# Neighbourhood attention: a pair's inverse softmax sums written broadcast by VectorE and turned by four transposes

**Profile.** How to read it: one execution, slowest core, us unless ns; L and a number is a source line. 1 busy time by engine, 2 the same in 40 slices (tenths; PEclk the granted TensorE clock), 3 DMA queues, 4 the chain that set the end, 5 groups by cost and what they waited for, 6 DMA issues and landing times.

```text
span 1258.8 us, 17082 instructions
## 1 busy us (share of the span) xinstructions
PE 1172.2 (93%) x5884; PEld 945.2 (75%) x5884; DVE 851.3 (68%) x1001; ACT 745.6 (59%) x947; POOL 247.5 (20%) x245
## 2 busy tenths in 40 slices
PE   5999999897899999999799998998978999999997
PEld 4878766586678888888678885667866788888885
DVE  4332166544698889888853324887446988898887
ACT  4333276525287878887443434786252888778872
POOL 3502565001110111000500071321001101111003
PEclk9999999898799999999989999999967999999999
DMA  9633143076499999998705140100845999999985
GB/s 297 182 107 125 67 119 88 1 269 219 161 352 373 390 389 391 394 384 332 269 17 200 67 147 31 45 29 1 317 151 180 343 388 394 386 391 393 383 309 201
DMA packets 131028, 292.24 MB, mean 232 GB/s; under 512 B 14376, under 2 KB 20664, under 8 KB 130976
## 3 DMA queue, kind: packets, MB, share of 16 engines
q1 hardware_dynamic: 113552, 253.57, 56.1%
q0 software_dynamic: 7072, 17.34, 4.3%
q10 hardware_dynamic: 10352, 20.63, 4.2%
HBM read 278.37 MB, written 21.52 MB: 238 GB/s over the span
## 4 chain that ended last, share of the span: by engine, by line
PE 82%; DVE 7%; issue 3%; ACT 3%; DMA 3%; POOLq 0%; DVEq 0%; POOL 0%; SPq 0%; ACTq 0%
PE psum L1785 28%; PE psum L2116 26%; PE psum L2141 11%; PE psum L2101 2%; PE psum L1973 2%; PE psum L1909 2%; PE psum L1805 1%; PE psum L1812 1%; PE psum L1881 1%; PE psum L1759 1%; PE psum L1989 1%; DVE ring_rounded L1503 1%; PE psum L1893 1%; PE psum L1980 1%; DMA ring<-y_rows,slot_of 1%
## 5 line engine op out<-in xcount | busy, mean ns | idle before, releaser
L2116 PE MATMUL psum<-ring_rounded,work_rounded 128*128 128x512 f32 x512 | 201.0, 393 | 0.0
L1785 PE MATMUL psum<-work_rounded,hT_rounded 128*128 128x512 f32 x448 | 176.4, 394 | 2.2 <-DVE ring_rounded L1252 2.2
L1785 PE MATMUL psum<-ring_rounded,hT_rounded 128*128 128x512 f32 x448 | 171.4, 394 | 0.0
L1785 PE MATMUL psum<-work_rounded,h_rounded 128*128 128x512 f32 x416 | 163.0, 392 | 0.0
L2141 PE MATMUL psum<-down_hi_rounded,work_rounded 128*128 128x512 f32 x480 | 156.7, 397 | 0.0
L1503 DVE TENSOR_TENSOR ring_rounded<-ring,down_hi_rounded 128x2048 fp32r<-128x2048 f32 x60 | 134.8, 2288 | 31.1 <-ACT down_hi_rounded L1124 31.1
L1503 DVE TENSOR_TENSOR ring_rounded<-ring,h_rounded 128x2048 fp32r<-128x2048 f32 x64 | 143.8, 2286 | 0.7 <-ACT h_rounded L1124 0.7
L1252 DVE TENSOR_TENSOR ring_rounded<-ring,work_rounded 128x2048 fp32r<-128x2048 f32 x28 | 64.2, 2293 | 117.8 <-ACT work_rounded L873 117.8
L1503 DVE TENSOR_TENSOR ring_rounded<-ring,hT_rounded 128x2048 fp32r<-128x2048 f32 x64 | 143.7, 2284 | 0.0
L1124 ACT ACTIVATE h_rounded<-ring 128x2048 fp32r<-128x2048 f32 x64 | 119.1, 1917 | 5.2 <-DMA h_rows<-h 5.2
L1124 ACT ACTIVATE hT_rounded<-ring 128x2048 fp32r<-128x2048 f32 x64 | 118.7, 1905 | 0.0
(11 more groups left out here) (208 smaller groups left out, 2141.2 us busy)
## 6 DMA issues: line engine op xcount, KB each, us to landing
ring<-in_moe_w_gate SPq DMA_DIRECT2D x64, 1024.0 KB, 9.6
ring<-in_moe_w_up SPq DMA_DIRECT2D x64, 1024.0 KB, 11.0
ring<-in_moe_w_down SPq DMA_DIRECT2D x64, 1024.0 KB, 11.9
y_rows<-work ACTq DMA_DIRECT2D x28, 512.0 KB, 6.9
ring<-in_na_w_qkv SPq DMA_DIRECT2D x12, 1024.0 KB, 9.1
ring<-in_diff_w_qkv SPq DMA_DIRECT2D x12, 1024.0 KB, 7.4
ring<-in_na_w_o SPq DMA_DIRECT2D x4, 1024.0 KB, 6.1
h_rows<-h ACTq DMA_DIRECT2D x8, 512.0 KB, 5.2
```

What stands on the lines that cost most here:

```text
L1785: ins = pe.matmul(bank(b0 + t), rounded(l), rounded(r[:, k, :]), start=b == 0 and k == 0 and n == 0, stop=b == 1 and k == 3 and n == 2)
L2116: ins = pe.matmul(bank(to), rounded(l[:, k, :]), rounded(r), start=k == 0 and n == 0, stop=k == KD - 1 and n == 2)
```

**Starting point.**

| what | value |
|---|---|
| profiled execution, device time | 1260.63 us |
| its span | 1258.8 us |
| granted TensorE clock, mean | 0.966 |
| PE busy | 1172.2 us (93%) |
| DVE busy | 851.3 us (68%) |
| ACT busy | 745.6 us (59%) |
| layer 0's attention, from the first to the last turned sums | 171.4 to 248.8 us |
| the eight products that turn a pair's sums (L1920), chain of waits from 160 to 262 us | 8.0% |

**Task.**

```python
def one_row(r):
    ...
    s = (jnp.einsum('bqhd,bkqwhd->bhqkw', q_r, k_win).astype(jnp.float32) * scale
         + bias.astype(jnp.float32)[None])
    p = jax.nn.softmax(s.reshape(b, NA_HEADS, GRID_W, kh * WIN_COLS), axis=-1)
    p = p.reshape(s.shape).astype(v.dtype)
    return jnp.einsum('bhqkw,bkqwhd->bqhd', p, v_win)
```

**Modification.** VectorE writes the reciprocals of a pair's sums into a 128 x 4 x 128 tile, each of the 8 sums of a partition repeated over 64 columns, in one instruction that reads the sums through a broadcast. TensorE turns this tile by four 128 x 128 transposes instead of eight products of a broadcast weight with the identity. The tile `o_sb` was so far used only for two small products in the setup and by layer 1; the old tile `rsum` is dropped. `P` is 128, `TT` 4, `HD` 64.

```diff
-        rsum = cut(TT, 2)
...
                     def over_sums(j, m):
 
                         dve.wait_ge(exp_ready, j * 8 + 8)
-                        dve.reciprocal(rsum, sums_of[m]).then_inc(rsum_ready, 1)
+                        dve.reciprocal(o_sb[:].rearrange("p t (n d) -> p t n d", n=2),
+                                       sums_of[m].unsqueeze(3).to_broadcast([P, TT, 2, HD])).then_inc(rsum_ready, 1)
...
                         pe.wait_ge(kT_ready, copied)
                         pe.wait_ge(rsum_ready, j + 1)
-                        for t in range(TT):
-                            for n in range(2):
-                                ins = pe.matmul(psum[n * HD:(n + 1) * HD, 0, t * P:(t + 1) * P],
-                                                rsum[:, t, n:n + 1].to_broadcast([P, HD]), ident, start=True, stop=True)
-                        ins.then_inc(rsum_turned, 1)
+                        four_tiles(0, o_sb).then_inc(rsum_turned, 1)
```

**Outcome.** The edit hardly moved the run time (+0.48%).

The changed kernel takes 1267.46 us in the median of 6 runs (1265.52 to 1271.01), the kernel before 1261.53 us in the median of 6 (1258.82 to 1264.87). The ratio is 1.0048 with a 95% interval of 1.0032 to 1.0065: slower by about half a per cent, 5.9 us. The profiled execution took 1267.39 us, its span is 1265.6 us.

The account below looks back on a forecast made before the run. The prediction took a 10.6 us step, its chain mostly over TensorE, as the bound; the longer reciprocal's 1.1 us delay less 0.43 us saved gave some 0.6 us, seven steps 4.3 us: 1266.2 us, between 1258 and 1277.

Parts of the forecast that it names:

- That a reciprocal costs more per element than other VectorE work: VectorE, each pair's reciprocal: growing from 8 to 512 elements of a partition at 5.3 ns an element makes about 2.9 us.
- The rival, that a long reciprocal runs at the 0.75 us of another VectorE instruction over 512 elements: VectorE's reciprocal: nothing is pushed back, each pair keeps 0.4 us, kernel 1258.5 us; no separate chance given.
- What it pushes back: VectorE's queue: 0.38 us idle absorbs part, the other 2.3 us delay the copy of k; turning starts about 1.1 us later.
- What the transposes save: TensorE, turning the sums: four transposes take 0.66 us against 1.09 us for eight products, about 0.43 us less a step.
- The sum: Whole kernel: ScalarE's copy some 0.6 us late a step, seven steps give 4.3 us, total 1266.2 us.
- seven equal steps: Attention steps: each of seven loses some 0.6 us, 4.3 us together.
- the last reciprocal would hide under the last product with V: End of the attention: the last pair's reciprocal hides under the last product with V, so only seven steps count.

**Why the prediction was right, and which terms were off.**

**The cause.** The kernel is 5.9 us slower because one VectorE instruction per pair grew from 0.19 to 3.34 us, and VectorE runs its queue in order: the scores of tiles 2 and 3 and the copy of the next pair's k stand behind it, and TensorE turns the sums only after that copy, as both use the same bank of PSUM. In the changed kernel TensorE idles 1.34 us for the copy before the turning in six of the seven steps. Shown by taking the long reciprocal away: with the reciprocal of 8 elements back, followed by a 0.43 us copy that spreads it over 64 columns, and the four transposes kept, the kernel took 1257.44 us against 1262.49 us before (ratio 0.9948 to 0.9992). With the long reciprocal kept and eight products put back it took 1273.26 us (ratio 1.0057 to 1.017).

**That a reciprocal costs more per element than other VectorE work.** Forecast from reciprocals of 2, 4 and 8 elements (161, 178 and 193 ns), 5.3 ns an element, 2.9 us for 512. This was the term that decided the sign, and it was right in kind and 13% short in size, 0.44 us: it took 3.34 us, which is (3342 - 193) / 504 = 6.2 ns an element. The difference between 4 and 8 elements alone, 3.8 ns, would have given 2.1 us and no loss. The rival, that a long reciprocal runs at the 0.75 us of another VectorE instruction over 512 elements, is out. The Trainium skill, VectorE: DVE Perf Modes, section "First, the fixed hardware budget", says that reciprocal is an iterative division with a repeat count of 8. That it is a slower operation than a copy agrees with the traces (3.34 us against means of 0.48 and 0.54 us for 512 elements). If the repeat count meant eight clocks for each element, the 0.96 GHz of the same page's section "Specifications" would make an estimate of 4.3 us; the measurement is 3.34 us, so that reading does not hold here.

**What it pushes back.** The prediction let 0.38 us of VectorE's idle time absorb part of the growth and pushed the rest on to the copy of k, 2.3 us late, and the turning, 1.1 us late. The trace has, counted from the same scores of tile 1, the copy of k 2.63 us later and the turning 1.42 us later. That is the longer reciprocal, 0.44 us over its forecast, less some 0.1 us more of absorbed idle time than was forecast.

**What the transposes save.** Forecast 0.43 us a step, from 1.09 and 0.66 us. Behind a wait of TensorE this held: with the long reciprocal in both kernels the products cost 0.45 us a step more than the transposes. Where TensorE comes to the turning without a pause, as with the short reciprocal, it is 0.59 us a step. The 0.66 us was the recorded length of four transposes whose weight loads started together with them; in the kernel with the short reciprocal the loads start 0.11 us ahead, the record is 0.60 us, and it overlaps the matmuls before it. In the chain of waits the four transposes then take 0.45 us, the eight products of the kernel before 1.05 us.

**The sum.** Forecast 0.6 us a step over seven steps, 4.3 us, 1266.2 us; its own 1.1 us less 0.43 us, not rounded down, would have been 4.7 us. Measured: 0.78 us once, 0.96 us five times, 0.40 us in the seventh step, where the turning doesn't wait for a copy of k, and 0.24 us back at the end, 5.7 us up to the end of the attention in the profiled executions and 5.9 us in the medians. The term that was mis-sized is the length of the reciprocal (0.44 us short); seven equal steps were too many by about one, which took back about 1 us. That the two errors point opposite ways is luck. The range of 1258 to 1277 us was three times as wide as the effect, so that the time lies in it says little; the waits in the trace say more. That the last reciprocal would hide under the last product with V held: it starts at 249.4 us and takes 3.34 us, and the transposes behind the product start at 254.1 us.

**What was not weighed.** The exponentials of tiles 2 and 3 wait 16.5 us in all for late scores in the changed kernel. They looked like a second cause, and are not: with the reciprocal moved behind the copy of k that wait fell to 1.2 us and the kernel took 1279.12 us. In the changed kernel ScalarE still idles 0.97 us for the turned sums in each of the first six steps after those exponentials, so it has time to spare as long as the turned sums come later still.

**What to carry to other kernels.**

Before an operation is widened to save another engine work, price it by element from the sizes that the trace has, and separately for each operation: between 2 and 8 elements the slope of the reciprocal was 5.3 ns an element already, and 512 elements took 3.34 us. Do the slow operation on the few values and spread the result by a copy. And look at what stands behind it in the same queue: here the instructions that used the result were not held up by the result, which was ready about 1 us before TensorE was free, but by a copy behind two tiles' scores in VectorE's queue, which frees a bank of PSUM.

**What the runs showed that was not expected.**

With the short reciprocal, the broadcast copy into a 128x512 tile in SBUF took 0.43 us in most of its eight instances and 479 ns in their mean; the copy of k, as many elements but from PSUM and multiplied by a factor, takes 0.75 us.

TensorE's granted clock fell in the middle of the stage in the two kernels where its pauses before the turning were longer. In the changed kernel it idled 1.34 us there and the whole stretch from 160 to 228 us ran at 1.00, that is 2.4 GHz. With the reciprocal behind the copy of k it idled 1.96 to 2.07 us; the first step ran at 1.00, and the five after it had a mean granted clock of 0.87, 0.75, 0.89, 0.87 and 0.75, with 0.50, that is 1.2 GHz, between 201 and 206 us. With the sums first copied over 64 columns and then inverted in place it idled 1.80 to 2.28 us in five steps and 0.60 us in one, and three steps had a mean of 0.87, 0.75 and 0.72. So part of those two kernels' loss is the clock's: the five steps of the first take 12.8 to 15.0 us where its step at full clock took 12.25 us, and two of the second take 13.0 and 13.5 us where its first took 12.0 us. The Trainium skill, TensorE: Matmul & The Clock Gate, describes in Part 1 a clock gate with these two levels, which agrees. Which pause it takes can't be read from these runs: steps between pauses of 1.88 and 1.80 us and of 2.28 and 1.91 us ran at 1.00 all the same.
